# Eight-core transformer block: the first three weight blocks as plain loads in halves, the first four split steps one k tile at a time

## The diff under test

- Blocks 0, 1 and 2 are loaded by plain transfers in six halves, issued from ScalarE's queue, on every core. Before, only block 0 was. GpSimd's indirect loads start with block 3, once the second half of block 1 has landed.
- Slots 3 to 6 are zeroed by GpSimd, 7 to 9 by VectorE and 10 by ScalarE, all ahead of GpSimd's first indirect load; before, GpSimd zeroed five of its slots between loads.
- Token quarters 2 and 3 are issued only when the second half of block 0 and the first half of block 1 have landed.
- In the first four steps ScalarE, VectorE and TensorE hand over one k tile at a time (weights 128x512, tokens 128x256). Before, this held for the first two k tiles; the rest went by weight halves (128x1024) and token quarters, and the next step's tokens were split between the halves of a step.

```diff
-DVE_ZEROES, ACT_ZEROES, POOL_ZEROES = (1, 2), (4,), (5, 6, 3, 7, 8, 9, 10)
+PLAIN = 3
+POOL_ZEROES, DVE_ZEROES, ACT_ZEROES = (3, 4, 5, 6), (7, 8, 9), (10,)
...
+        def wait_half(eng, s, half):
+
+            if s < PLAIN:
+                eng.wait_ge(S[f"plain_landed{s}_{half}"], 16)
+            else:
+                wait_landed(eng, PLACE["kv", s])
+
+        def wait_tokens(eng, k):
+
+            eng.wait_ge(S["xT_first" if k < 2 else f"xT_landed{k // 4}"], 16)
...
-            for c in range(1, 4):
-                quarter(c)
-            wait_block(3)
+            quarter(1)
+            wait_half(sp, 0, 1)
+            quarter(2)
+            wait_half(sp, 1, 0)
+            quarter(3)
+            wait_landed(sp, PLAIN)
             sp.dma_start(h_own_T[:, :, :], own_rows).then_inc(S["own_T_landed"], 16)
...
-            for s in POOL_ZEROES[0:2]:
+            for s in POOL_ZEROES:
                 zero(s)
...
             pool.wait_ge(S["rows_landed"], 16)
-            for n in range(1, SLOTS):
-                if n in POOL_ZEROES[2:]:
-                    zero(n)
+            wait_half(pool, 1, 1)
+            for n in range(PLAIN, SLOTS):
                 gather(n)
...
+                if s < KV_BLOCKS:
+                    for i in range(4):
+                        k = 4 * s + i
                         pe.wait_ge(S["first_h_hi"], k + 1)
+                        w_up, w_low = w_hi[i // 2], lower_half(s, i // 2)
+                        for m, (w, h) in enumerate(((w_up, h_hi), (w_low, h_hi), (w_up, h_lo))):
+                            if m:
+                                pe.wait_ge(S["first_w_lo" if m == 1 else "first_h_lo"], k + 1)
                             for f in range(4):
                                 end = nc.tensor.matmul(pair[f // 2][:, f % 2 * SEQ:(f % 2 + 1) * SEQ],
+                                                       w[:, i % 2 * COL + f * P:i % 2 * COL + (f + 1) * P], h[:, k, :],
...
+                        if i % 2:
+                            end.then_inc(S["block_done" if i == 3 else "kv_half_done"], 1)
+                    return
...
-            act.dma_start(ring[0][:, 0:SB // 2], wstream[0, :, 0:SB // 2]).then_inc(S["first_landed0"], 16)
-            act.dma_start(par[:, :], params).then_inc(S["par_landed"], 16)
-            act.dma_start(ring[0][:, SB // 2:SB], wstream[0, :, SB // 2:SB]).then_inc(S["first_landed1"], 16)
...
+            for n in range(PLAIN):
+                for half in range(2):
+                    part = slice(half * SB // 2, (half + 1) * SB // 2)
+                    act.dma_start(ring[n][:, part], wstream[n, :, part]).then_inc(S[f"plain_landed{n}_{half}"], 16)
+                    if n == 0 and half == 0:
+                        act.dma_start(par[:, :], params).then_inc(S["par_landed"], 16)
...
+            def split_tiles(s):
+
+
+                for i in range(4):
+                    k, half = 4 * s + i, i // 2
+                    if i % 2 == 0:
+                        wait_half(act, s, half)
+                        if s and half:
+                            act.wait_ge(S["block_done"], PLACE["kv", s - 1] + 1)
+                        elif s:
+                            act.wait_ge(S["kv_half_done"], s)
+                    cols = slice(i % 2 * COL, (i % 2 + 1) * COL)
+                    nc.scalar.activation(w_hi[half][:, cols], ring[s][:, i * COL:(i + 1) * COL], ACT.Copy).then_inc(
+                        S["first_w_hi"], 1)
+                    wait_tokens(act, k)
+                    nc.scalar.activation(h_hi[:, k, :], x_T[:, k, :], ACT.Copy,
+                                         scale=par[:, C_GMIX + k:C_GMIX + k + 1]).then_inc(S["first_h_hi"], 1)
...
             for s in range(STEPS):
-                if s == 0:
-                    first_split()
-                    upper_parts(1)
-                elif s < KV_BLOCKS - 1:
-                    split(s, (0,))
-                    upper_parts(s + 1)
-                    split(s, (1,))
+                if s < KV_BLOCKS:
+                    split_tiles(s)
+                    squares(s)
                 else:
                     split(s)
```

More of the change, by code:

```diff
@@ L342, in build @@
         tp = banks[6:8]
-        names = """first_landed0 first_landed1 xT_first first_w_hi first_w_lo first_h_hi first_h_lo const_landed rows_landed own_T_landed xT_landed0 xT_landed1 xT_landed2 xT_landed3 own_ready h_lo_ready xres_landed pool_zeroed dve_zeroed act_zeroed par_landed x_landed0 x_landed1 ws_landed gate_landed
+        names = """xT_first first_w_hi first_w_lo first_h_hi first_h_lo const_landed rows_landed own_T_landed xT_landed0 xT_landed1 xT_landed2 xT_landed3 own_ready xres_landed pool_zeroed dve_zeroed act_zeroed par_landed x_landed0 x_landed1 ws_landed gate_landed
             masks_landed gains_landed w2_landed out_stored
@@ L347, in build @@
             kv_done kv_stored0 kv_stored1 tp_ready tp_stored0 tp_stored1 dve_step act_step
-            hi_ready lo_ready kv_half_done h_hi_ready lr_hi_ready lr_lo_ready squares_ready folded ws_ready ms_ready root_ready rs_ready
+            hi_ready lo_ready kv_half_done squares_ready folded ws_ready ms_ready root_ready rs_ready
             ms_in_ready ones_ready diag_ready attn_ready
@@ L353, in build @@
         S = {n: ctx.enter_context(nc.semaphore(n)) for n in names + [f"landed{s}" for s in range(SLOTS + EARLY + LATE)] + [
-            f"pair_landed{d}" for d in range(DOUBLE_SLOTS)]}
+            f"pair_landed{d}" for d in range(DOUBLE_SLOTS)] + [f"plain_landed{n}_{half}" for n in range(PLAIN) for half in range(2)]}
         block = ctx.enter_context(nc.Block())
@@ L400, in wait_landed @@
             slot, held, _ = PLACES[n]
-            if n:
-                eng.wait_ge(S[f"landed{slot}"], 16 * (held + (slot != 0)))
+            eng.wait_ge(S[f"landed{slot}"], 16 * (held + (slot >= PLAIN)))
+        def wait_half(eng, s, half):
[5 more added lines that the diff above has]
+            eng.wait_ge(S["xT_first" if k < 2 else f"xT_landed{k // 4}"], 16)
         def by_tile(t, u=0, f=4):
@@ L423, in quarter @@
                 sp.dma_start(x_T[:, 4 * c:4 * c + 4, :], x_rows[c]).then_inc(S[f"xT_landed{c}"], 16)
-            def wait_block(n):
-                slot, held, _ = PLACES[n]
-                sp.wait_ge(S[f"landed{slot}"], 16 * (held + 1))
             sp.dma_start(x_T[:, 0:2, :], x_rows[0, :, 0:2 * SEQ]).then_inc(S["xT_first"], 16)
@@ L440, in _ @@
             sp.dma_start(gains_sb[:, :], out_gains).then_inc(S["gains_landed"], 16)
-            sp.wait_ge(S["h_lo_ready"], KV_BLOCKS)
+            sp.wait_ge(S["first_h_lo"], KT)
             sp.wait_ge(S["squares_ready"], 4)
@@ L469, in gather @@
                     pool.wait_ge(S["dve_zeroed"], DVE_ZEROES.index(n) + 1)
-                    if DVE_ZEROES.index(n) < len(ACT_ZEROES):
-                        pool.wait_ge(S["act_zeroed"], DVE_ZEROES.index(n) + 1)
+                    if n == DVE_ZEROES[0]:
+                        pool.wait_ge(S["act_zeroed"], 1)
                 elif n in ACT_ZEROES:
@@ L509, in next_block @@
                 if n < SINGLES:
-                    wait_landed(pe, n)
+                    if n >= PLAIN:
+                        wait_landed(pe, n)
                     return ring[PLACES[n][0]][:, :]
@@ L599, in kv_block @@
                 next_block()
-                if s == 0:
-                    for k in range(2):
+                if s < KV_BLOCKS:
+                    for i in range(4):
+                        k = 4 * s + i
                         pe.wait_ge(S["first_h_hi"], k + 1)
[L603 to L607, removed]
+                        w_up, w_low = w_hi[i // 2], lower_half(s, i // 2)
+                        for m, (w, h) in enumerate(((w_up, h_hi), (w_low, h_hi), (w_up, h_lo))):
+                            if m:
+                                pe.wait_ge(S["first_w_lo" if m == 1 else "first_h_lo"], k + 1)
                             for f in range(4):
                                 end = nc.tensor.matmul(pair[f // 2][:, f % 2 * SEQ:(f % 2 + 1) * SEQ],
[L610 to L617, removed]
+                                                       w[:, i % 2 * COL + f * P:i % 2 * COL + (f + 1) * P], h[:, k, :],
+                                                       start=k == 0 and f % 2 == 0 and m == 0,
+                                                       stop=k == KT - 1 and f % 2 == 1 and m == 2)
+                        if i % 2:
+                            end.then_inc(S["block_done" if i == 3 else "kv_half_done"], 1)
+                    return
+                for half in range(2):
+                    pe.wait_ge(S["lo_ready"], 2 * (s - KV_BLOCKS) + half + 1)
                     w_up, w_low = w_hi[half], lower_half(s, half)
@@ L657, in low_rank @@
                 pe.wait_ge(S["ws_ready"], 1)
-                pe.wait_ge(S["h_lo_ready"], KV_BLOCKS)
+                pe.wait_ge(S["first_h_lo"], KT)
                 bank = take_tp("glr")
```

(55 more changed lines are left out.)

## The computation

```python
h = rms_norm(x, g_mix[l])            # x: 256 tokens x 2048
z = h @ w_in[l]
gq, gk, gv, gr, glr, nq, nkv, ngate, mgate = jnp.split(z, split_points, axis=-1)
```

## Baseline

| what | value |
|---|---|
| time, median of 3 | 840.76 us (838.78 to 844.73) |
| span of the profiled execution, slowest core | 839.0 us |
| spans of computing cores 1, 3, 5, 7 | 838.2, 836.8, 838.3, 839.0 us |
| TensorE busy | 761.3 us (91%) |
| mean DMA rate | 395 GB/s |
| indirect ring load, issue to landing, median | 16.7 us |
| plain half of a block (x2) | 6.4 us |
| `h_own_T` load | 10.0 us |

### Its profile

How to read it: one execution, slowest core, us unless ns; L and a number is a source line. 1 busy time by engine, 2 the same in 40 slices (tenths; PEclk the granted TensorE clock), 3 DMA queues, 4 the chain that set the end, 5 groups by cost and what they waited for, 6 DMA issues and landing times.

```text
span 839.0 us, 9542 instructions; the slowest of 8 cores (763.8 to 839.0 us)
## 1 busy us (share of the span) xinstructions
PE 761.3 (91%) x4156; PEld 393.0 (47%) x4156; DVE 200.8 (24%) x309; ACT 144.6 (17%) x214; POOL 244.6 (29%) x236
## 2 busy tenths in 40 slices
PE   5999999999999999999999999997878777877875
PEld 4975756757767665556344433332222223422221
DVE  5653663322253132332333210100010000000001
ACT  6521442121111222321242100200000000000000
POOL 6724353433233333442211122222122122112100
PEclk9899999999999999999999999999999999999999
DMA  8999999988869999999999999999999999999994
GB/s 315 389 405 426 370 385 387 394 322 330 351 248 377 399 354 379 401 427 426 431 432 425 373 392 428 434 429 432 428 434 428 434 428 434 427 433 429 431 430 197
DMA packets 34756, 331.29 MB, mean 395 GB/s; under 512 B 4117, under 2 KB 4245, under 8 KB 6170
## 3 DMA queue, kind: packets, MB, share of 16 engines
q0 software_dynamic: 31824, 321.93, 93.1%
q1 hardware_dynamic: 2458, 7.64, 2.5%
q10 hardware_dynamic: 432, 1.10, 0.4%
HBM read 330.13 MB, written 0.52 MB: 394 GB/s over the span
## 4 chain that ended last, share of the span: by engine, by line
PE 67%; DMA 29%; DVE 1%; issue 1%; ACT 1%; ACTq 0%; DVEq 0%; POOLq 0%
PE bank L590 36%; DMA double<-wpairs,row_index 28%; PE bank L633 16%; PE bank L625 5%; PE bank L737 2%; PE bank L648 2%; DMA ring<-wstream 1%; PE bank L775 1%; PE bank L800 1%; PE bank L534 1%; PE bank L785 1%; PE bank L723 0%; DVE ring_lo L1336 0%; PE bank L797 0%; PE bank L695 0%
## 5 line engine op out<-in xcount | busy, mean ns | idle before, releaser
L476 POOL DMA_INDIRECT ring<-wstream,row_index x135 | 145.5, 1078 | 230.0 <-PE bank L633 126.2
L590 PE MATMUL bank<-double,f_T 128*64 128x512 f32 (+1 forms) x768 | 160.1, 562 | 35.2 <-DMA double<-wpairs,row_index 35.2
L496 POOL DMA_INDIRECT double<-wpairs,row_index x86 | 85.4, 993 | 314.9 <-PE bank L590 254.9
L590 PE MATMUL bank<-ring,h_own_T 128*64 128x512 f32 x576 | 128.7, 596 | 0.0
L590 PEld LDWEIGHTS bank<-double,f_T 128*64 128x64 f32 x768 | 53.9, 136 | 136.9 <-issue 89.3
L633 PE MATMUL bank<-h_hi,w_hi 128*128 128x256 f32 x376 | 110.1, 293 | 5.8 <-DVE ring_lo L1336 3.2
L1336 DVE TENSOR_TENSOR ring_lo<-ring,w_hi 128x1024 fp32r<-128x1024 f32 x63 | 76.9, 1224 | 155.4 <-ACT w_hi L1008 150.7
L633 PE MATMUL bank<-h_lo,w_hi 128*128 128x256 f32 x376 | 107.5, 286 | 0.0
L633 PE MATMUL bank<-h_hi,ring_lo 128*128 128x256 f32 x376 | 107.4, 286 | 0.0
L1008 ACT ACTIVATE w_hi<-ring 128x1024 fp32r<-128x1024 f32 x62 | 65.5, 1057 | 234.5 <-PE bank L633 184.5
L590 PE MATMUL bank<-double,act_T 128*64 128x512 f32 x352 | 80.6, 599 | 24.3 <-DMA double<-wpairs,row_index 24.2
(11 more groups left out here) (194 smaller groups left out, 543.3 us busy)
## 6 DMA issues: line engine op xcount, KB each, us to landing
ring<-wstream,row_index POOLq DMA_INDIRECT x135, 16.7
h_tok<-x_all SPq DMA_DIRECT2D x2, 1024.0 KB
x_T<-x_rows SPq DMA_DIRECT2D x3, 512.0 KB
double<-wpairs,row_index POOLq DMA_INDIRECT x86, 38.7
ring<-wstream ACTq DMA_DIRECT2D x2, 512.0 KB, 6.4
x_T<-x_rows SPq DMA_DIRECT2D x2, 256.0 KB, 6.2
h_own_T<-own_rows SPq DMA_DIRECT2D x1, 512.0 KB, 10.0
ws<-wsmall SPq DMA_DIRECT2D x1, 512.0 KB
```

The costliest lines, as they stand in the source:

```text
L476: nc.gpsimd.indirect_dma_start(ring[PLACES[n][0]][:, :], None, stream_rows, bass.IndirectOffsetOnAxis(ap=row_index[:, 0:1], axis=0), eleme ...
L496: nc.gpsimd.indirect_dma_start(double[d][:, :], None, pair_rows, bass.IndirectOffsetOnAxis(ap=row_index[:, 0:1], axis=0), element_offset=m ...
L590: end = nc.tensor.matmul(acc_of(name)[j * T:(j + 1) * T, 0:width], stationary(name, k, j), w[:, i * width:(i + 1) * width], start=k == 0 a ...
```

## On the chip

Change in run time: +0.28%.

The changed kernel takes 843.88 us in the median, the kernel before 840.71 us (20 runs each). The ratio is 1.0028 with a 95% interval of [1.0016, 1.0040], that is 2.4 us. The forecast was 835.5 us, within 831 to 840.

What follows compares the result with a forecast made beforehand. It took TensorE's early waits and slow clock as the bound, then VectorE's 3.5 us ahead of step 4. A gain of 5 to 7 us less 0 to 2, about 5 us, gave 835.5 us, range 831 to 840.

Steps and rivals of the forecast that it cites:

- TensorE's two waits inside the first steps go.: First two blocks' steps: most of TensorE's waits of 2.61 and 2.92 us would go, as k tiles need only small pieces.
- Issuing six halves may cost ScalarE 0.5 to 1 us.: Kernel start: six halves issued by ScalarE ahead of its table load and zeroing may cost 0.5 to 1 us.
- Block 3 lands at 20 to 22 us, so step 4 starts at 34 to 36 us.: Ahead of step 4: if block 3 lands then, step 4 can start 5 to 7 us earlier than before.
- A half clock could take back some 2 us.: Around step 4: TensorE would stand 2 to 4 us, and a half clock afterwards could cost some 2 us.
- A shift survives to the end: Rest of kernel: TensorE paces the stream at 210 to 252 us, so all that follows moves with the 5 us gain.
- The way named for the other side: First loads: idle cores' plain reads slow them, waits only move, longer slow stretch follows; about 843 us, no separate chance given.

## Afterwards

### Why the prediction was wrong

It said that the kernel would gain about 5 us; it lost 2.4. Point by point:

- **"TensorE's two waits inside the first steps go."** Right. Before, TensorE stood 1.5 to 3.2 us at each of the two on three of the four computing cores; after, it ran from its start to the end of step 3 without a wait. With the hand-over by k tile alone, and the loads, zeroing and token order of before, the kernel took 0.9982 of the time before [0.9965, 0.9998], some 1.5 us less. The term was of the right sign and too large: in the profiled execution of that kernel step 4 started 1.1 to 2.7 us earlier on three cores and 0.5 us later on the fourth, since TensorE still waited for block 1 and VectorE still had 3.5 us of work ahead of step 4.
- **"Issuing six halves may cost ScalarE 0.5 to 1 us."** Mis-sized: over the four computing cores ScalarE's first rounding stood at 7.6 to 8.9 us before and at 10.6 to 11.6 us after, since the five last issues took 5.73 us on core 1 and the table load and a zeroed slot came behind them. It isn't the cause, though: with blocks 1 and 2 as whole plain loads TensorE began at 8.9 to 9.8 us on all four cores, stood 2.3 to 3.5 us ahead of step 4, and the kernel was at 1.0022 [0.9998, 1.0045]; with blocks 1 and 2 issued by SyncE, TensorE began at 9.9 us on one core and then stood 5.46 us. The Trainium skill, "DMA: Bandwidth & Descriptors", section "Issuing engines are not separate DMA queues", says that spreading the issues over engines only saves the issuing engine's own time; here that time was 5.73 us, and the saving of it did not shorten the kernel.
- **"Block 3 lands at 20 to 22 us, so step 4 starts at 34 to 36 us."** This is the step that failed. Block 3 landed at 25.4 to 27.9 us, `h_own_T` 9.1 us after that on the two slowest cores, and step 4 started at 38.3 to 40.8 us. The 20 to 22 us had no source, and they were earlier than the 22.6 to 23.2 us of the kernel before, although the change lets the load of block 3 start only when the second half of block 1 has landed. GpSimd issued it at 18.8 to 20.4 us, and block 3 came 6.5 to 7.7 us later. Taking GpSimd's wait for block 1 away did not mend it: block 3 then landed at 22.0 to 23.3 us, but block 2 came late and step 4 started at 45.0 to 46.6 us. By 20 us the computing cores had 4.7 to 4.9 MB instead of 5.8 to 6.2, and by 45 us 13.7 to 14.4 instead of 15.8 to 16.1.
- **"A half clock could take back some 2 us."** Right in kind: step 4's 48 matmuls took 7.31 and 8.55 us on the two cores that had stood 3.7 and 3.2 us ahead of it, and 5.98 on the other two. Since step 4 began on those two within 0.5 us of where it had before, this clock is most of what they lost (1.32 of 1.80 us, and all of 2.53 us).
- **"A shift survives to the end."** Right: the slowest core was 1.80 us late at step 5 and 1.80 us late at 570 us, where the part bound by the DMA engines begins; for the second slowest it was 2.53 us at both.
- **The way named for the other side** (plain blocks read by the idle cores too slow the first loads, the waits only move, 843 us) is close to what happened, at 843.88 us; its first half is only a part of the cause.

The main cause of the outcome is the new loading of the first blocks, with the zeroing and the token order that belong to it. That is shown by the hand-over alone, at 0.9982, against the full change, at 1.0028. The larger part of the difference, 0.0027, goes with the plain loads of blocks 1 and 2 and the stream held back behind them: with these two blocks indirect again the kernel was at 1.0001 [0.9983, 1.0018]. As this interval still touches the full change's [1.0016, 1.0040], that share is likely and not shown.

How the loading costs time is read from the traces. It landed 1.7 to 2.1 MB less in each computing core by 45 us, which at the 420 GB/s that these cores moved at 35 to 45 us is an estimate of 4 to 5 us of the stream. Block 3 landed 2.8 to 4.7 us later than before and `h_own_T` behind it, TensorE stood ahead of step 4, and on two cores its clock fell. The count of bytes alone does not order the kernels, though: without the hold on the stream 14.8 to 14.9 MB had landed by 45 us, more than in the changed kernel, and it took 1.0071; which blocks come first matters as well.

No single wait carries it. With `h_own_T` asked for earlier the kernel stayed at 1.0029: three cores started step 4 at 37.8 to 39.1 us, and the fourth at 42.6 us, after ScalarE had stood 5.54 us in step 2 for something that the trace doesn't name. With SyncE issuing as well it was at 1.0036, the wait on the latest core now being for block 8 at 45.1 us; with the stream not held back it was at 1.0071, since the last half of block 2 then took 28 us. The Trainium skill, "DMA: Bandwidth & Descriptors", section "Queues, rings and completion order", says that a DMA engine takes turns between the queues that have work; those 28 us agree, and no run here shows the turns themselves.

Why fewer bytes land has one shown part and one argued. Shown: cores pairwise share the memory. When the idle cores were made to read blocks 1 and 2 too, with nothing changed on the computing cores, core 1 moved 325 GB/s at 15 to 20 us while its neighbour moved 339; without those reads it moved 418. The time rose by 0.0014, within the intervals. The Trainium skill, "HBM Reference", section "Specifications (TRN2)", puts the two cores of a pair at about 716 GB/s together, and near 425 for one that streams alone; the highest sum of a pair in these runs at 10 to 20 us is 717 (362 and 355, in the kernel with blocks 1 and 2 as whole plain loads), and core 1 of the kernel before moved 422 at 30 to 35 us, when its neighbour moved nothing, so the traces agree. But the sharing can account for a part of the stretches only: in the changed kernel the pairs, which can reach 717, summed to 635 to 670 GB/s at 10 to 15 us, to 577 to 604 at 15 to 20 us, and to 317 to 417 at 20 to 25 us, where the computing cores still moved only 275 to 357 (341 to 405 before). Argued for that last stretch: the stream begins at 19 to 20 us instead of 8 to 9, and with the first indirect loads only starting, the DMA engines of cores 1 and 5 were busy for 0.80 and 0.75 of the time, at 295 and 275 GB/s; on cores 3 and 7 it was 0.93 and 0.97. What the token order and the zeroing ahead cost, and whether rows of 4 KB are slower than rows of 8 KB, stays open.

### What to carry to other kernels

Before reordering the first loads of a kernel whose DMA engines are busy from the start, find for each deadline when its load can be asked for, what stands ahead of it, and how many bytes must have landed, with the rate that the new loads will have; here a load that could not start before 18.8 us was counted on at 20 to 22 us. The finer hand-over between engines paid while the loads stayed as they were. A plain load on all cores isn't free because some of the cores are idle: they share the memory with the cores that work (325 instead of 418 GB/s here). And when the last link of a chain is cut and the time stays, look what the engines stand for next: here another wait came up each time.

### What the runs showed of the hardware that was not expected

- Six plain halves issued in a row did not go out at 0.45 us each: the last five held ScalarE's queue for 5.73 to 6.67 us on the four computing cores, while the transfers were just beginning. An engine with work due soon should not issue them ahead of it.
- With the indirect stream running beside the two queues of plain loads, the last 512 KB half of block 2 took 28 us from issue to landing; in the changed kernel, which holds the stream back, the slowest recorded of the six halves took 15.9 to 17.7 us on the four computing cores.
- TensorE's clock was at 0.50 at 10 to 15 us, the lower of its two levels, 1.2 of 2.4 GHz, on the core that stood 3.3 us ahead of its first step; in the kernel before, with 0.83 us there, it was 1.00 in that stretch and fell at 20 us, after waits of 3.2 and 2.2 us on the same core. The length of the last wait alone does not tell: ahead of step 4 a wait of 2.42 us left its 48 matmuls at 5.99 us on one core (blocks 1 and 2 as whole plain loads), and one of 1.95 us was followed by 7.47 us on another (blocks 1 and 2 indirect again).
